# The stick-breaking heads of the first block: softplus split into two rounded parts, rounded masks and tables, and a new order around the V product

**Profiler page.** The page is one execution under the profiler, slowest core; times in us unless marked ns, Lnnn a source line. Parts: engine busy times, 40 slices in busy tenths (PEclk is TensorE's granted clock), DMA queues, the critical chain, the costliest instruction groups (busy, mean ns, idle before and its releaser), DMA issues. The chain is left out here.

```text
span 2709.7 us, 29529 instructions
## 1 busy us (share of the span) xinstructions
PE 2562.9 (95%) x12449; PEld 1925.3 (71%) x12449; DVE 1212.5 (45%) x1653; ACT 834.9 (31%) x1175; POOL 477.6 (18%) x369
## 2 busy tenths in 40 slices
PE   8999999999999999999999999999998989979873
PEld 5888887656888888888888756888886657744321
DVE  4333347534553434544446543553434576442113
ACT  4322232255322324322233245332223443231002
POOL 3201230002220223211230002320123113021111
PEclk9999999999999999999999989999998999979997
DMA  4222242201333323332232200233323210339995
GB/s 162 89 94 100 86 140 83 78 1 47 124 132 124 133 74 128 140 124 109 101 106 91 76 16 31 95 152 131 121 85 101 75 63 2 145 149 411 421 420 221
DMA packets 54890, 337.53 MB, mean 125 GB/s; under 512 B 8218, under 2 KB 8226, under 8 KB 17634
## 3 DMA queue, kind: packets, MB, share of 16 engines
q1 hardware_dynamic: 49634, 323.43, 31.8%
q0 software_dynamic: 4976, 12.15, 1.2%
q10 hardware_dynamic: 144, 0.00, 0.0%
HBM read 331.35 MB, written 12.59 MB: 127 GB/s over the span
## 5 line engine op out<-in xcount | busy, mean ns | idle before, releaser
L205 PE MATMUL psum<-h_hi,w_hi 128*128 128x512 f32 x1904 | 752.9, 395 | 5.5 <-ACT h_hi L224 4.2
L227 DVE TENSOR_TENSOR w_lo<-ring,w_hi 128x1024 fp32r<-128x1024 f32 x358 | 461.1, 1297 | 652.1 <-ACT w_hi L224 651.6
L205 PE MATMUL psum<-h_lo,w_hi 128*128 128x512 f32 x1904 | 744.7, 391 | 2.6 <-POOL h_lo L227 1.5
L205 PE MATMUL psum<-h_hi,w_lo 128*128 128x512 f32 x1904 | 743.5, 391 | 0.0
L224 ACT ACTIVATE w_hi<-ring 128x1024 fp32r<-128x1024 f32 x358 | 370.6, 1040 | 774.8 <-PE psum L205 711.2
L205 PEld LDWEIGHTS psum<-h_hi,w_hi 128*128 128x128 f32 x1904 | 359.2, 189 | 88.6 <-issue 12.2
L205 PEld LDWEIGHTS psum<-h_lo,w_hi 128*128 128x128 f32 x1904 | 358.9, 189 | 84.6 <-issue 5.5
L205 PEld LDWEIGHTS psum<-h_hi,w_lo 128*128 128x128 f32 x1904 | 358.9, 188 | 74.8
L205 PE MATMUL psum<-hidden_hi,w_hi 128*128 128x512 f32 x704 | 273.9, 389 | 0.0
L205 PE MATMUL psum<-hidden_lo,w_hi 128*128 128x512 f32 x704 | 273.9, 389 | 0.0
L205 PE MATMUL psum<-hidden_hi,w_lo 128*128 128x512 f32 x704 | 273.9, 389 | 0.0
(11 more groups left out here) (207 smaller groups left out, 2141.4 us busy)
## 6 DMA issues: line engine op xcount, KB each, us to landing
ring<-ffn_in SPq DMA_DIRECT2D x88, 1024.0 KB, 5.3
expert_ring<-moe_in SPq DMA_DIRECT2D x52, 1024.0 KB, 27.0
ring<-ffn_out SPq DMA_DIRECT2D x32, 1024.0 KB, 5.0
expert_ring<-moe_down SPq DMA_DIRECT2D x26, 1024.0 KB, 28.2
ring<-w_mod SPq DMA_DIRECT2D x24, 1024.0 KB, 4.9
ring<-mix_w_in SPq DMA_DIRECT2D x20, 1024.0 KB, 4.9
ring<-moe_in SPq DMA_DIRECT2D x12, 1024.0 KB, 27.5
ring<-ffn_out SPq DMA_DIRECT2D x16, 512.0 KB, 3.7
```

The source lines that it names most:

```text
L205: return self.e.matmul(out, lhsT, rhs, start=start, stop=stop, skip_group_check=loose) if self.e else UNBUILT
L227: return self.e.tensor_tensor(out, a, b, op) if self.e else UNBUILT
```

**Old kernel.**

| what | value |
|---|---|
| time, median of 3 runs | 2711.24 us (2708.22 to 2711.64) |
| profiled execution | 2711.58 us, span 2709.7 us |
| TensorE (PE) | 2562.9 us busy, 95% |
| VectorE (DVE) | 1212.5 us, 45% |
| ScalarE (ACT) | 834.9 us, 31% |
| GpSimd (POOL) | 477.6 us, 18% |
| fp32r matmuls of h_hi by w_hi, 512 columns | 1904, mean 395 ns |
| DMA | 337.53 MB, mean 125 GB/s |

**Computes.**

```python
z = jnp.einsum("bqhd,bkhd->bhqk", qi, k) * scale
mask = kpos[None, :] < qpos[:, None]
log_beta = jax.nn.log_sigmoid(z)
log_not = jnp.where(mask, jax.nn.log_sigmoid(-z), 0.0)
remain = lax.cumsum(log_not, axis=3, reverse=True) - log_not
w = jnp.where(mask, jnp.exp(log_beta + remain), 0.0)
return jnp.einsum("bhqk,bkhd->bqhd", w, v)
...
y = jnp.concatenate([y_conv, y_sb, y_r], axis=-1)
return y @ w_out
```

**Patch.**

- Softplus of a head is rounded to fp32r by ScalarE (`sp_high`), and GpSimd makes the rest (`sp_low`). Both parts lie in the memory of `h_hi` and `h_lo`, which the projections no longer need by then. The suffix sums are then ten single-pass matmuls for each of the two parts.
- Identity, mask and the two tables of the sums are rounded once by ScalarE into an fp32r buffer; a small DMA brings three of them. The masks become single-pass.
- The sums of head 0 move ahead of the scores of head 1. V tiles 1 and 3 are scaled by ScalarE, 0 and 2 by VectorE, and the eight taps of the convolution come behind them.

```diff
@@ -66,7 +66,6 @@
     t["ident"] = np.eye(P)
     t["ones"] = np.ones((P, P))
     ...
-    t["mean64"] = same64 / 64.0
     t["centre64"] = np.eye(P) - same64 / 64.0
     t["neg_suffix"] = -1.0 * (row >= col)
     t["neg_ones"] = -np.ones((P, P))
@@ -126,12 +125,13 @@
 CONSTS = constant_tables()
 
 TABLES = {
-    "first": ["swap64", "centre64", "neg_suffix", "neg_ones", "not_before", "cos64", "sin64"] + [f"decay{i}" for i in range(RET_HEADS)],
+    "first": ["swap64", "centre64", "cos64", "sin64"] + [f"decay{i}" for i in range(RET_HEADS)],
+    "rounded": ["neg_suffix", "neg_ones", "not_before"],
     "second": ["swap32", "incl", "later", "incl2", "neg_incl2", "not_later2", "eye2"] + [f"level{i}" for i in range(6)]
     + ["cos32", "sin32", "inv_count0", "inv_count1"],
     "experts": ["before", "pick_id", "slot_id", "expert_id", "group_id", "expert_at", "rank_at", "block_at"],
 }
-TABLES["common"] = [k for k in CONSTS if k not in TABLES["first"] + TABLES["second"] + TABLES["experts"]]
+TABLES["common"] = [k for k in CONSTS if k not in sum(TABLES.values(), [])]
 TABLE_AT = {g: offsets([(k, CONSTS[k].shape[1]) for k in names]) for g, names in TABLES.items()}
 PARAM_AT, PARAM_W = offsets([
     ("ffn1_norm", DEPTH * KD), ("mix_norm", DEPTH * KD), ("ffn2_norm", DEPTH * KD), ("final_norm", KD),
@@ -383,7 +383,9 @@
                     sbuf(f"{name}_tables", [P, TABLE_AT[group][1]], F32, m) if group else None)
     ffn_mem = [ffn_memory(f) for f in range(N_FFN)]
     first_arena, _ = arena_memory("first", 2 * KD)
-    mix_mem = [arena_memory("mixer1", 43, "first")] * DEPTH
+    with ExitStack() as m:
+        mix_mem = [(sbuf("mixer1_arena", [P, 43 * T], F32, m), sbuf("mixer1_tables", [P, TABLE_AT["first"][1]], F32, m))] * DEPTH
+        rounded = sbuf("mixer1_rounded", [P, TABLE_AT["rounded"][1] + P], F32R, m)
     with ExitStack() as m:
         y_mem = sbuf("y", [P, 24 * T], F32R, m)
     mix2_mem = arena_memory("mixer2", 43, "second")
@@ -775,6 +777,7 @@
     OUT_BANKS = ((0, 1), (2, 7), (3, 4), (5, 6))
     Y_HI, Y_LO = (Q_R, Q_R + 1, VPAD, VPAD + 1, 0, 1, 2, 3), (K_R, K_R + 1, ACC, ACC + 1, 4, 5, 6, 7)
     Y_RET, Y_CONV, Y_SB = 0, 2, 4
+    tables_staged = mix_mem[0][0][:, (TEMP + 6) * T:(TEMP + 6) * T + TABLE_AT["rounded"][1]]
     r_col = small[:, 96:96 + NT]
 
     padded = signal("padding_zeroed", same=gained)
@@ -816,6 +819,24 @@
     ret_silu = signal("retention_gate", same=gate_silu)
     ret_normed = signal("retention_normed", same=softplus)
 
+    tables_rounded = signal("tables_rounded", same=v_turned)
+    v_rows_scaled = signal("v_rows_scaled", same=v_turned)
+    sp_high = signal("softplus_high", same=c_exp)
+    sp_low = signal("softplus_low", same=sp_masked)
+
+    def exact(name):
+
+        lo, hi = TABLE_AT["rounded"][0].get(name, (TABLE_AT["rounded"][1], TABLE_AT["rounded"][1] + P))
+        return rounded[:, lo:hi]
+
+    def v_scaled(L, t):
+
+        return (v_rows_scaled if t % 2 else projected).at((L, V_SB + t))
+
+    def sp_part(part, i):
+
+        return part.rearrange("p k n -> p (k n)")[:, 1280 * (i % 2):1280 * (i % 2 + 1)]
+
     def mix_tile(layer, i, n=1):
         return mix_mem[layer][0][:, i * T:(i + n) * T]
 
@@ -880,7 +901,7 @@
         sb_scores_tensor(e, L, 0)
         ret_mix_tensor(e, L, 2)
         for t in range(NT):
-            claim(e, V_BANKS[t], projected.at((L, V_SB + t)))
+            claim(e, V_BANKS[t], v_scaled(L, t))
         k0 = 0
         while k0 < KD:
             s = e.sub
@@ -895,14 +916,16 @@
                     m = three(e, psum[:, V_BANKS[t], :], h_hi[:, k0 + k, tok], h_lo[:, k0 + k, tok], w_hi[:, b, c],
                               w_lo[:, b, c], k0 + k == 0, k0 + k == KD - 1, (), ())
             k0 += kn
-            m.then_inc(*products.inc(("sub", s), *[("v", L)] * (k0 == KD)))
-
+            m.then_inc(*products.inc(("sub", s), *[("v_first", L)] * (k0 == 4), *[("v", L)] * (k0 == KD)))
+
+        sb_mix_tensor(e, L, 0)
         for i in range(SB_HEADS):
             if i + 1 < SB_HEADS:
                 sb_scores_tensor(e, L, i + 1)
             if i and i % 2 == 0:
                 sb_out_tensor(e, L, i - 2)
-            sb_mix_tensor(e, L, i)
+            if i:
+                sb_mix_tensor(e, L, i)
             if i in (0, 3):
                 ret_centre_tensor(e, L, i // 3)
             elif i in (1, 5):
@@ -967,25 +990,28 @@
             claim(e, banks[bi], sb_weight.at((L, i, bi)))
         e.wait_ge(*projected.at((L, Q_SB + i // 2)))
         e.wait_ge(*projected.at((L, K_SB + i // 2)))
+        e.wait_ge(*tables_rounded.at(0))
         for kt in SB_ORDER:
             _, bi, c = SB_PART[kt]
             n = T - kt * P
             e.matmul(psum[:, banks[bi], c:c + n], k[rows, kt * P:(kt + 1) * P], q[rows, kt * P:T], c == 0, False, loose=True)
-            m = e.matmul(psum[:, banks[bi], c:c + P], K("ident"), mix_table(L, "not_before"), False, True, loose=True)
+            m = e.matmul(psum[:, banks[bi], c:c + P], exact("ident"), exact("not_before"), False, True, loose=True)
         m.then_inc(*sb_scored.inc((L, i)))
 
     def sb_mix_tensor(e, L, i):
-        banks, sp = SB_BANKS[i % 2], soft(L, 1 + i % 2)
-        e.wait_ge(*softplus.at((L, i)))
-        for kt in SB_ORDER:
-            _, bi, c = SB_PART[kt]
-            for kj in range(kt, NT):
-                off, n = SB_PART[kj][0], T - kj * P
-                dst = c + (kj - kt) * P
-                m = e.matmul(psum[:, banks[bi], dst:dst + n], mix_table(L, "neg_suffix" if kj == kt else "neg_ones"),
-                             sp[:, off:off + n], False, True, loose=True)
-            if kt in (0, SB_ORDER[-1]):
-                m.then_inc(*suffixed.inc((L, i, kt)))
+        banks = SB_BANKS[i % 2]
+        for part, ready in ((h_hi, sp_high), (h_lo, sp_low)):
+            sp = sp_part(part, i)
+            e.wait_ge(*ready.at((L, i)))
+            for kt in SB_ORDER:
+                _, bi, c = SB_PART[kt]
+                for kj in range(kt, NT):
+                    off, n = SB_PART[kj][0], T - kj * P
+                    dst = c + (kj - kt) * P
+                    m = e.matmul(psum[:, banks[bi], dst:dst + n], exact("neg_suffix" if kj == kt else "neg_ones"),
+                                 sp[:, off:off + n], False, True, loose=True)
+                if part is h_lo and kt in (0, SB_ORDER[-1]):
+                    m.then_inc(*suffixed.inc((L, i, kt)))
 
     def sb_out_tensor(e, L, i):
 
@@ -994,7 +1020,7 @@
             e.wait_ge(*sb_weight.at((L, h, 2)))
         for kt in range(NT):
             off, n = SB_PART[kt][0], T - kt * P
-            e.wait_ge(*projected.at((L, V_SB + kt)))
+            e.wait_ge(*v_scaled(L, kt))
             for h in (i, i + 1):
                 m = e.matmul(psum[rows_of(h), SB_OUT, kt * P:T], mix_tile(L, V_SB + kt)[:, h * HEAD:(h + 1) * HEAD],
                              soft(L, 3 + h % 2)[:, off:off + n], kt == 0, kt == NT - 1)
@@ -1091,12 +1117,12 @@
         split_lo(e, 2)
         sb_scores_vector(e, L, 0)
         split_lo(e, 2)
-        conv(8)
         e.wait_ge(*products.at(("v", L)))
         e.wait_ge(*rooted.at(("r_col", L)))
-        for t in range(NT):
+        for t in (0, 2):
             e.tensor_scalar(mix_tile(L, V_SB + t), psum[:, V_BANKS[t], :], r_col[:, t:t + 1], None, ALU.mult).then_inc(
                 *projected.inc((L, V_SB + t)))
+        conv(8)
         for i in range(SB_HEADS):
             if i + 1 < SB_HEADS:
                 sb_scores_vector(e, L, i + 1)
@@ -1160,10 +1186,19 @@
     def sb_scores_vector(e, L, i):
         sp, ex = soft(L, 1 + i % 2), soft(L, 0)
         e.wait_ge(*sb_log.at((L, i)))
-        e.wait_ge(*(suffixed.at((L, i - 2, SB_ORDER[-1])) if i >= 2 else ret_mixed.at((L, 2 + i))))
+        if i >= 2:
+            e.wait_ge(*sp_low.at((L, i - 2)))
+        else:
+            e.wait_ge(*ret_mixed.at((L, 2 + i)))
         for bi, (a, b) in enumerate(SB_SPANS):
             e.scalar_tensor_tensor(sp[:, a:b], psum[:, SB_BANKS[i % 2][bi], 0:b - a], 0.0, ex[:, a:b], ALU.max,
                                    ALU.add).then_inc(*softplus.inc(*[(L, i)] * (bi == 2)))
+
+    def sp_low_gpsimd(e, L, i):
+        e.wait_ge(*sp_high.at((L, i)))
+        e.wait_ge(*softplus.at((L, i)))
+        e.tensor_tensor(sp_part(h_lo, i), soft(L, 1 + i % 2), sp_part(h_hi, i).bitcast(F32), ALU.subtract).then_inc(
+            *sp_low.inc((L, i)))
 
     def conv_taps_vector(e, L, a, b):
         vpad = vpad_of(L)
@@ -1220,6 +1255,10 @@
             s = mix_tile(L, TEMP + n)
             e.wait_ge(*conv_scaled.at((L, "g", n)))
             e.activation(s, s, ACT.Sigmoid).then_inc(*conv_sigmoid.inc((L, n)))
+        if L == 0:
+            e.wait_ge(*tables_loaded.at(0))
+            e.activation(rounded[:, 0:TABLE_AT["rounded"][1]], tables_staged, ACT.Copy).then_inc(*tables_rounded.inc())
+            e.activation(exact("ident"), K("ident"), ACT.Copy).then_inc(*tables_rounded.inc(0))
         split_hi(e, 2 * 4)
```

(39 more changed lines are left out.)

**Effect.** The kernel needs nearly the same time, 0.24% less.

The changed kernel takes 2703.07 us (2699.26 to 2706.6, 13 runs) beside 2708.84 us for the kernel before, measured together with it (13 runs). The ratio is 0.9976 with a 95% interval of 0.9968 to 0.9984: 6 us faster, where 36 us were forecast. The profiled execution has a span of 2702.7 us.

What follows compares the result with a forecast made beforehand. TensorE was taken as the bound, busy 72.8 of 75.6 us. Per layer 4 + 6.5 + 7 x 1.4 = 20 us, less 2 us; two layers give 36 us, so 2711.2 becomes 2675 us (2657 to 2697).

Steps and rivals of the forecast that it cites:

- The wait ahead of the heads goes away: Before the stick-breaking heads: TensorE's 4.35 us idle for VectorE's V scaling goes, about 4 us a layer, plus 6.5 us half clock.
- A loop of 9.2 us a head instead of 10.6: Steady stick-breaking loop: suffix sums fall from 4.6 to about 2.6 us, masks lose perhaps 0.8; 7 x 1.4 us per layer.
- The rival: waits pull the clock to half, 2763 us: Every head: TensorE's new waits halve its clock, 15 us a head instead of 10.6, about 2763 us; chance of slower 0.05.
- The wait of some 5 us at the start, priced at 2 us: Start of the heads: TensorE waits some 5 us for head 1's two parts; 2 us per layer beyond the loop's count.
- GpSimd's part fits beside other work: Each head's low part on GpSimd, 3.2 us, fits beside the next scores, except at the start.

**Why the prediction was wrong.**

The forecast was 2675 us (2657 to 2697), 36 us faster; measured were 2703.07 us, ratio 0.9976 (0.9968 to 0.9984), 6 us faster. The direction held by luck: the heads, from which the whole gain was to come, took as long as before, 91.8 and 92.2 us in the two layers instead of 92.1 and 92.3. The 6 us came from the output projection behind them, 48.9 and 49.0 us instead of 52.1 and 52.3, a stretch that the forecast didn't count. The main cause: the new order removed one hole ahead of the heads and opened another of the same size two heads later, where ScalarE, which works in program order, waited 5.3 us for one copy by VectorE that stood behind five convolution taps. On top of that, with the shorter sums TensorE ran at half clock for 38 and 44 us of the heads in the two layers, instead of 17 and 21 us, and their gain never reached the end.

- **The wait ahead of the heads goes away (4 us a layer, and 6.5 us of half clock).** The hole did go, as forecast: head 0's sums began as the V product ended. But the new order put alone into the kernel before gave a ratio of 0.9997 (0.9987 to 1.0006): a wait of 4.09 us for ScalarE ahead of head 3's scores had taken the place of the 4.35 us, with the same 17 us of half clock in layer 0. ScalarE had stood 5.6 us for the copy. With the order and VectorE's copy ahead of the taps, the float32 kernel took 2691.46 us (0.9940, 0.9922 to 0.9958), with 3 us at half clock in each layer. The forecast's 21 us for this part were nearly right, 16 us by the ratio and 18 us in the heads by the profile, but only once that copy is early. The step that failed followed ScalarE's work for the stick-breaking heads alone; the square of the centred retention heads, which stands in its queue ahead of head 2's three steps, was left out.
- **A loop of 9.2 us a head instead of 10.6 (7 x 1.4 us a layer).** The parts of it were well sized. The suffix sums took 2.8 us instead of 4.4 (from their first matmul to the next one behind them), with 2.6 forecast; scores and masks took 3.9 us at the full clock, as forecast; the low part took 3.05 us, with 3.2 forecast. The pace was another: 12.0 us a head in the changed kernel between head 1 and head 7 of layer 0, and 10.3 us with the copy early. The rounding without the new order made the kernel slower, 2717.35 us (1.0034, 1.0021 to 1.0046), with 51 us at half clock in layer 0. Added to the new order and the early copy it brought nothing that could be measured: 0.9928 (0.9911 to 0.9944) with it, 0.9940 (0.9922 to 0.9958) without. Where the clock stayed full the shorter sums did pay: with the copy early and idle matmuls added, heads 2 and 3 of layer 0 took 19.7 us, and 24.9 us in float32 with the same order and copy. Over heads 4 to 7 of the same two kernels it was 46.5 us at a mean clock of 0.77 against 38.8 us at 1.00. The step that failed is the assumption that TensorE's full clock, which it had while it was the bound, would stay when it no longer was.
- **The rival: waits pull the clock to half, 2763 us.** Half clock came, in parts of the heads and not in all: a head took 12.0 us in layer 0, where the rival had 15. But waits are only part of the reason. The first fall, at 550 us, came as TensorE stopped, after 11.7 us of the heads' work in which it shows as busy without a break. Useless matmuls in TensorE's waits made the changed kernel faster, 2692.83 us (0.9941, 0.9922 to 0.9960). In layer 1 the heads went from 92.2 to 87.2 us as half clock went from 44 to 21 us, so there the clock, and not only the chain over the other engines, held the time up; in layer 0 the heads gained nothing. The forecast gave the rival a chance and left it out of its sum, where a part of it belonged.
- **The wait of some 5 us at the start, priced at 2 us.** It came as 2.24 and 0.62 us ahead of head 1's two parts. Behind it came 3.11 us ahead of head 3's scores, for ScalarE. At 550 us the clock fell, and but for 3 us (560 to 564) it stayed at half until 574. Between the ends of head 1's and head 2's sums lay 18.8 us instead of 12.7 in the kernel before; with the copy early it was 10.2 us. All of the 8.8 us by which the changed kernel led at head 1 were gone at head 7.
- **GpSimd's part fits beside other work.** For TensorE it mostly did. For VectorE it did not: five taps that took 3.39 us in the kernel before took 6.05 us beside it, and it is behind those taps that the copy stood. That made the hole no longer than in float32, though: ScalarE waited 5.3 us for the copy here, and 5.6 us with the new order alone.

The copy moved ahead of the taps made the changed kernel faster by 14 us, to 2689.0 us (0.9928, 0.9911 to 0.9944). That accounts for half of the 28 us between forecast and measurement. The rest, 14 us, no run isolates. Half clock stays in that kernel for 31 and 34 us in the two layers, and is the likely reason; that isn't shown. Useless matmuls added to it gave 2687.18 us (0.9910, 0.9893 to 0.9926), which isn't different from the copy alone: the heads of layer 1 gained 3.5 us, and those of layer 0 lost 7 us, where twenty of the matmuls held back head 1's sums. What lets the clock fall in work without a wait stays open too.

**What to carry to other kernels.**

When a wait is removed in front of a pipeline, follow every engine's program order past it: the next instruction that stands in a queue for something unrelated takes the wait over. In the trace it shows as an idle time with another releaser: 4.35 us for VectorE in the kernel before, and 4.09 us for ScalarE with the new order alone.

When a kernel comes out a little faster, look where. Here the stretch that was changed gained 0.5 us in both layers together, and the stretch behind it 6.4 us. The forecast's direction was right, and its reason was not.

Making the bounding engine's work shorter by a third is worth what the next chain allows, at the clock that the engine will then have. Where TensorE's clock was full while it was the bound, price the shortened stretch at both clocks, and weigh both.

**What the runs showed of the hardware.**

TensorE's clock fell to half not only behind waits. In the changed kernel with the copy early and useless matmuls in its waits it fell inside 8 us in which TensorE shows as busy without a break (542 to 550 us, mean 0.55), in scores on 64 rows and single-pass masks of 128 columns. In the float32 kernel with the same order and copy, with sums of 4.4 us instead of 2.8 us in front and float32 masks, it stayed full (mean 1.00 over 541 to 551 us). The Trainium skill, "TensorE: Matmul & The Clock Gate", section "Part 1: The HAM clock gate", says that the gate goes by how busy TensorE has been recently. The falls inside waits agree with it: in the kernel before, the mean was 0.66 over the 20 us that begin with the 4.35 us wait. In the window from 542 to 550 us the profile shows no idle time that would explain the fall.

GpSimd and VectorE slow each other down. Eight taps took 5.38 us alone, in the kernel before, and 8.07 us beside a low part of 3.29 us, with the rounding alone. In the changed kernel a low part took 2.94 us while VectorE stood idle, and 3.37 us beside five taps. One small operation shows it best, a per-partition addition on 128x512 that took 0.49 us before its low part began and 3.00 us beside it:

```profile
612.61 0.49 DVE L232 TENSOR_SCALAR mixer_arena<-mixer_arena,param 128x512 f32<-128x512 f32 x1
...
613.30 3.21 POOL L227 TENSOR_TENSOR h_lo<-mixer_arena,h_hi 128x1280 fp32r<-128x1280 f32 x1 [7.15 <-ACT h_hi L224]
...
613.80 3.00 DVE L232 TENSOR_SCALAR mixer_arena<-mixer_arena,param 128x512 f32<-128x512 f32 x1
```

This is the trace of the changed kernel, layer 0. The Trainium skill, "GPSIMD Engine Reference", section "8. Key points", names this contention, on the SBUF interfaces that the two share, for VectorE instructions in a two-port mode or with two SBUF inputs; the taps have two such inputs, and the trace agrees with 3.39 and 6.05 us for five of them.

Narrow single-pass matmuls cost little extra. In the changed kernel the ten of one part, 128 to 512 columns wide and 2,560 columns in all, took 1.32 to 1.48 us at the full clock, from the first one's start to the next matmul behind them. That is 0.52 to 0.58 ns a column, against 0.44 in the projections' single-pass matmuls of 512 columns, which follow each other every 0.23 us. In float32 the same ten took 4.4 us.
